# The last three down products of each feed-forward block kept in eight PSUM banks, and the norm behind them

**Trace summary.** The page is one execution under the profiler, slowest core; times in us unless marked ns, Lnnn a source line. Parts: engine busy times, 40 slices in busy tenths (PEclk is TensorE's granted clock), DMA queues, the critical chain, the costliest instruction groups (busy, mean ns, idle before and its releaser), DMA issues.

```text
span 2960.0 us, 38636 instructions
## 1 busy us (share of the span) xinstructions
PE 2747.2 (93%) x13699; PEld 2336.9 (79%) x13699; DVE 2228.0 (75%) x3561; ACT 960.8 (32%) x1254; POOL 406.3 (14%) x275
## 2 busy tenths in 40 slices
PE   4977789997999999899999997999999987999998
PEld 4663457897999999899999994888877832788886
DVE  5467745999899976688888877787886465478786
ACT  3221433343344433333333332222233254322222
POOL 0000000013122236433333330000000000000000
PEclk9986898999999999999999997999999998999998
DMA  5225001246777889999999980222222200122231
GB/s 218 93 94 194 32 29 59 86 183 218 260 298 295 299 327 358 352 343 344 349 345 345 352 311 36 86 92 99 92 79 100 86 15 1 50 102 97 92 107 50
DMA packets 158891, 515.53 MB, mean 174 GB/s; under 512 B 11728, under 2 KB 77648, under 8 KB 127056
## 3 DMA queue, kind: packets, MB, share of 16 engines
q1 hardware_dynamic: 109696, 326.62, 31.1%
q0 software_dynamic: 36864, 134.23, 12.4%
q10 hardware_dynamic: 12240, 53.48, 4.5%
HBM read 461.86 MB, written 52.43 MB: 174 GB/s over the span
## 4 chain that ended last, share of the span: by engine, by line
PE 68%; DVE 18%; DMA 7%; issue 3%; ACT 3%; POOL 1%; SPq 0%; DVEq 0%; ACTq 0%
PE ps L370 19%; PE ps L374 19%; PE ps L373 19%; DMA sb_rows<-u_rows,sb_row_at 4%; PE ps L1990 3%; DVE sb_wL L340 2%; PE ps L255 2%; DVE sb_rows L1262 1%; DMA sb_stage<-w_ada_l 1%; PE ps L2176 1%; DVE sb_stats L1654 1%; PE ps L1734 1%; PE ps L1923 1%; DVE sb_ada_sum L1125 1%; DMA sb_xT<-x_l 1%
## 5 line engine op out<-in xcount | busy, mean ns | idle before, releaser
L370 PE MATMUL ps<-sb_hL,sb_wH 128*128 128x512 f32 (+1 forms) x2240 | 839.1, 375 | 37.4 <-DVE sb_wL L340 16.6
L374 PE MATMUL ps<-sb_hH,sb_wH 128*128 128x512 f32 (+1 forms) x2240 | 820.7, 366 | 0.0
L373 PE MATMUL ps<-sb_hH,sb_wL 128*128 128x512 f32 (+1 forms) x2240 | 820.1, 366 | 0.0
L340 DVE TENSOR_TENSOR sb_wL<-sb_stage,sb_wH 128x2048 fp32r<-128x2048 f32 (+2 forms) x256 | 536.8, 2099 | 170.1 <-ACT sb_wH L335 169.3
L335 ACT ACTIVATE sb_wH<-sb_stage 128x2048 fp32r<-128x2048 f32 (+2 forms) x256 | 445.4, 1757 | 327.5 <-PE ps L370 196.9
L370 PEld LDWEIGHTS ps<-sb_hL,sb_wH 128*128 128x128 f32 x2240 | 423.4, 189 | 104.0 <-issue 26.2
L373 PEld LDWEIGHTS ps<-sb_hH,sb_wL 128*128 128x128 f32 x2240 | 423.6, 189 | 52.8 <-issue 5.7
L374 PEld LDWEIGHTS ps<-sb_hH,sb_wH 128*128 128x128 f32 x2240 | 423.0, 189 | 50.1
L370 PE MATMUL ps<-sb_waL,sb_wH 128*128 128x384 f32 x1024 | 345.5, 337 | 14.4 <-issue 11.1
L373 PE MATMUL ps<-sb_waH,sb_wL 128*128 128x384 f32 x1024 | 344.4, 336 | 0.0
L374 PE MATMUL ps<-sb_waH,sb_wH 128*128 128x384 f32 x1024 | 344.4, 336 | 0.0
(11 more groups left out here) (342 smaller groups left out, 3285.8 us busy)
## 6 DMA issues: line engine op xcount, KB each, us to landing
sb_stage<-u_l SPq DMA_DIRECT2D x64, 1024.0 KB, 5.7
sb_stage<-v_l SPq DMA_DIRECT2D x64, 1024.0 KB, 7.8
sb_stage<-up_l SPq DMA_DIRECT2D x44, 1024.0 KB, 4.7
g_scratch<-sb_ga ACTq DMA_DIRECT2D x64, 384.0 KB, 6.4
w_scratch<-sb_wst ACTq DMA_DIRECT2D x12, 2048.0 KB, 9.5
sb_wg<-w_scratch SPq DMA_DIRECT2D x32, 768.0 KB, 6.3
sb_scr<-g_scratch SPq DMA_DIRECT2D x64, 384.0 KB, 4.7
sb_stage<-down_l SPq DMA_DIRECT2D x44, 512.0 KB, 3.2
```

The costliest lines, as they stand in the source:

```text
L340: dve.tensor_tensor(wL[k % SLOTS][:, 0:n], stage[k % STAGES][:, 0:n], wH[k % SLOTS][:, 0:n], ALU.subtract).then_inc(w_split, 1)
L370: m = pe.matmul(dst, lh, rl, start=first, stop=False)
L373: pe.matmul(dst, ll, rh, start=False, stop=False)
L374: return pe.matmul(dst, lh, rh, start=False, stop=last)
```

**Starting point.**

- time, median of 3 runs (lowest, highest): 2960.33 us (2958.13 to 2962.42)
- time of the profiled execution, and its span: 2961.87 us, 2960.0 us
- TensorE matmul busy: 2747.2 us, 93%
- VectorE busy: 2228.0 us, 75%
- ScalarE busy: 960.8 us, 32%
- chain that ended last: TensorE, VectorE, DMA: 68%, 18%, 7%
- L1534, VectorE adds a down product to xT, x352: mean 684 ns
- L340, VectorE makes the low part of a weight chunk, x256: mean 2099 ns
- L335, ScalarE makes the high part of a weight chunk, x256: mean 1757 ns

**Task.**

```python
def _rms_norm(x, gain, eps=NORM_EPS):
    y = xf * lax.rsqrt(jnp.mean(xf * xf, axis=-1, keepdims=True) + eps)
    return y * gain

def _conv_ffn(x, w_up, conv_w, conv_b, w_down):
    g, u = jnp.split(x @ w_up, 2, axis=-1)
    gc = conv_b + conv_w[0] * g_before + conv_w[1] * g + conv_w[2] * g_after   # along the tokens
    return (gelu(gc) * u) @ w_down                # D_FF = 2816: 22 tiles of 128

for i in range(2):
    hn = _rms_norm(h, mix_norm[i])
    y = pool_mixer(hn) if i == 0 else diff_attention(hn)     # the second begins with hn @ w_qkv
    h = h + y
    h = h + _conv_ffn(_rms_norm(h, ffn_norm[i]), ...)
return _rms_norm(h, final_norm)
```

**Change tried.** The last three down products (n = 0, 1, 2 for hidden tiles 19, 20 and 21) accumulate in PSUM, output d in bank (4 + d) % 8, and VectorE adds each output to xT once. TensorE takes them in the order of `steps`. The last hidden tile gets buffers of its own. For mix1 and final2, ScalarE writes the eight squares to eight tiles, VectorE adds them to one, and TensorE sums that tile alone over the features. For mix1 the sums stand in four columns, as for final2; the low halves are made between the adds; the first two tiles of w_qkv are done side by side (`pair`) ahead of the norm's sum; the root comes back through a matmul (`spread_root`) behind the third tile, and the values take it from the columns.

```diff
+            lastH, lastL = (sb(n, [P, T], F32R, scope=s10) for n in ("lastH", "lastL"))
-        COLUMN = ("norm1", "norm2", "final2")
+        COLUMN = ('norm1', 'norm2', 'mix1', 'final2')
+        RUNNING = ('mix1', 'final2')
 # ScalarE, norm
-                    act.activation(scr[:, k % 2, :], src(k), ACT.Square).then_inc(s["sq"], 1)
+                    act.activation(square(k) if name in RUNNING else scr[:, k % 2, :], src(k),
+                                   ACT.Square).then_inc(s["sq"], 1)
...
+                if name == "mix1":
+                    for c in beside:
+                        split_hi_at(act, c)
+                    beside = ()
                 act.wait_ge(s["rec"], n_at(name, "rec") + 1)
...
             split_hi_at(act, C_QKV)
-            split_hi_at(act, C_QKV + 1)
             norm("mix1", lambda k: xT[:, k, :], KT, dstH=hH, dstL=hL,
-                 ready=(s_f["added"], KT * (FT - 1)))
+                 ready=(s_f["added"], KT * (FT - 3)), beside=(C_QKV + 1,))
             for t in range(16):
                 if t % 2 == 0:
                     split_hi_at(act, C_QKV + t // 2 + 2)
                 act.wait_ge(s_turn["proj"], 12 + t + 1)
-                act.activation(dqk[:, t, :], ps[:, t % 2, :], ACT.Copy).then_inc(s_turn["copied"], 1)
+                act.activation(dqk[:, t, :], ps[:, t % 2 + (4 if t < 2 else 0), :], ACT.Copy).then_inc(s_turn["copied"], 1)
 # VectorE
+            def running_sum(name, k):
+                dve.wait_ge(s_norm["sq"], n_at(name, "sq") + k + 1)
+                if k >= 2:
+                    dve.wait_ge(s_norm["sum"], n_at(name, "sum") + k - 1)
+                dve.tensor_tensor(square(0), square(0), square(k), ALU.add).then_inc(s_norm["sum"], 1)
...
-                ffn_dve(l, c, FT - 1, splits=1, has_o=False, beside=lambda d: ffn_add(l, FT - 2, d))
-                for s0 in (FT - 1, FT):
-                    ffn_dve(l, c, s0, has_a=False, splits=0)
+                ffn_dve(l, c, FT - 1, splits=1, has_o=False, own=True)
+            def last_add(l, d):
+                at = f_at(l, "o") + KT * (FT - 3) + d + 1
+                dve.wait_ge(s_f["o"], at)
+                dve.tensor_tensor(xT[:, d, :], xT[:, d, :], ps[:, (4 + d) % 8, :], ALU.add).then_inc(s_f["added"], 1)
+            def last_adds(l, beside):
+                dve.wait_ge(s_f["added"], f_at(l, "added") + KT * (FT - 3))
+                for d in range(KT):
+                    last_add(l, d)
+                    if d >= 1:
+                        beside(d - 1)
+                dve.wait_ge(s_f["added"], f_at(l, "added") + KT * (FT - 2))
+                beside(KT - 1)
...
             split_lo_at(dve, C_QKV)
+            last_adds(0, lambda d: folded_low("mix1", lambda k: xT[:, k, :], d, hL, hH))
             split_lo_at(dve, C_QKV + 1)
-            dve.wait_ge(s_f["added"], KT * FT)
-            norm("mix1", lambda k: xT[:, k, :], KT, dstL=hL, dstH=hH)
-            root = scr[:, 6, :].unsqueeze(1).broadcast_to([P, 2, T])
+            for k in range(1, KT):
+                running_sum("mix1", k)
+            norm_root("mix1", KT)
+            dve.wait_ge(s_norm["spread"], 5)
+            root = ps[:, column_banks("mix1")[1], :].unsqueeze(1).broadcast_to([P, 2, T])
...
-            dve.wait_ge(s_f["added"], f_at(1, "added") + KT * FT)
+            last_adds(1, lambda d: running_sum("final2", d) if d >= 1 else None)
             norm("final2", lambda k: xT[:, k, :], KT, dst=lambda k: xT[:, k, :])
 # TensorE, norm
+                if name in RUNNING:
+                    pe.wait_ge(s["sum"], n_at(name, "sum") + nkt - 1)
+                    m = token_sums(pe, column_banks(name)[0], square(0), tab[:, ONES, 0:1], True, True)
+                    m.then_inc(s["sum"], 1)
+                    return
+            def pair(k, dsts, done, arriving):
+                wh = wH[k % SLOTS][:, :].rearrange("p (k n) -> p k n", k=KT)
+                wl = wL[k % SLOTS][:, :].rearrange("p (k n) -> p k n", k=KT)
+                for q in range(KT):
+                    pe.wait_ge(*arriving(q))
+                    for j in range(2):
+                        cols = slice(j * P, (j + 1) * P)
+                        m = three(pe, dsts[j], wh[:, q, cols], wl[:, q, cols], hH[:, q, :], hL[:, q, :], q == 0,
+                                  q == KT - 1, j == 0 and q == 0)
+                        if q == KT - 1:
+                            m.then_inc(done, 1)
+            def last_downs(l, c):
+                s = s_f
+                begins = {(1, 2): 1, (2, KT - 1): 1, (0, 0): 1}
+                steps = [(0, d) for d in range(6)] + [(1, 0), (1, 1), (0, 6), (0, 7), (2, 0), (2, 1)]
+                for d in range(2, KT):
+                    steps += [(1, d), (2, d)]
+                for n, d in steps:
+                    k, fh, fl = c + 2 * FT - 3 + n, (faH[1], faH[0], lastH)[n], (faL[1], faL[0], lastL)[n]
+                    if d == 0:
+                        chunk(k)
+                        pe.wait_ge(s["lo"], f_at(l, "lo") + FT - 2 + n)
+                    if n == 0 and d < 4:
+                        pe.wait_ge(s["added"], f_at(l, "added") + KT * (FT - 4) + 5 + d)
+                    if n == 0 and d in (4, 6):
+                        pe.wait_ge(s["act"], f_at(l, "act") + FT - 1 + d // 6)
+                    cols = slice(d * P, (d + 1) * P)
+                    m = three(pe, ps[:, (4 + d) % 8, :], wH[k % SLOTS][:, cols], wL[k % SLOTS][:, cols], fh[:, :],
+                              fl[:, :], n == 0, n == 2, (n, d) in begins)
+                    if n == 2:
+                        m.then_inc(s["o"], 1)
...
-                for s0 in range(FT - 2, FT + 1):
-                    ffn_pe(l, c, s0, has_a=False, down=FT + s0 - 1)
+                last_downs(l, c)
...
-            norm("mix1", KT)
             for t in range(17):
...
-                    tile(C_QKV + t // 2, t % 2, ps[:, t % 2, :], s_turn["proj"], halves_of("mix1") if t == 0 else None)
+                    if t == 0:
+                        pair(C_QKV, (ps[:, 4, :], ps[:, 5, :]), s_turn["proj"], halves_of("mix1"))
+                        norm("mix1", KT)
+                    elif t >= 2:
+                        tile(C_QKV + t // 2, t % 2, ps[:, t % 2, :], s_turn["proj"])
                 if t >= 1:
                     pe.wait_ge(s_turn["copied"], 12 + t)
...
+                    if t == 1:
+                        pe.wait_ge(s_norm["rec"], n_at("mix1", "rec") + 1)
                     if t == 2:
-                        pe.wait_ge(s_norm["rec"], n_at("mix1", "rec") + 1)
+                        spread_root("mix1", scr[:, 6, :], column_banks("mix1")[1], 5)
                     pe.matmul(ps[:, 2 + (t - 1) % 2, :], tab[:, SWAP64, :], dqk[:, t - 1, :], start=True,
                               stop=True).then_inc(s_turn["perm"], 1)
...
-                if j == 0:
-                    pe.wait_ge(s_turn["roped"], 8 + 1)
-                    for q in range(TT):
-                        m = pe.matmul(ps[:, 6, q:q + 1], scr[0:1, 6, q * P:(q + 1) * P], tab[0:1, ONES, 0:1],
-                                      start=True, stop=True)
-                    m.then_inc(s_dv["root"], 1)
```

More of the change, by code:

```diff
@@ L244, in build, with square @@
                      "mix1": "mix1", "ffn1": "ffn1", "final2": "final"}
-        COLUMN = ("norm1", "norm2", "final2")
+        COLUMN = ('norm1', 'norm2', 'mix1', 'final2')
+        RUNNING = ('mix1', 'final2')
+        def square(k):
+            return scr[:, (5, 0, 1, 2, 3, 4, 7, 8)[k], :]
         def column_banks(name):
-            return (0, 1) if name == "final2" else (4, 6)
+            return {"final2": (0, 1), "mix1": (0, 6)}.get(name, (4, 6))
         def token_sums(pe, bank, sq, weights, first, last):
@@ L307, in f_at @@
         def f_at(l, what):
-            return l * FT * {"proj": 2, "o": KT, "added": KT}.get(what, 1)
-        s_dv = sems("dvals", "v", "copied", "root")
+            return l * {"proj": 2 * FT, "o": KT * (FT - 2), "added": KT * (FT - 2)}.get(what, FT)
+        s_dv = sems("dvals", "v", "copied")
         s_da = sems("diff", "lam", "scores", "negmax", "exp", "probs", "trans", "at", "o")
@@ L554, in norm @@
                         act.wait_ge(ready[0], ready[1] + (k // 2 * 2 + 2 if pairs else k + 1))
-                    if k >= 2:
+                    if k >= 2 and name not in RUNNING:
                         act.wait_ge(s["sum"], n_at(name, "sum") + k - 1)
-                    act.activation(scr[:, k % 2, :], src(k), ACT.Square).then_inc(s["sq"], 1)
+                    act.activation(square(k) if name in RUNNING else scr[:, k % 2, :], src(k),
+                                   ACT.Square).then_inc(s["sq"], 1)
                     if name in FOLDED and not late:
@@ L834, in _, with ffn_act @@
                 act.activation(colr[:, 2 + 5 * q, :], colr[:, 1 + 5 * q, :], ACT.Sqrt).then_inc(s_norm["root"], 1)
-            def ffn_act(l, c, s0, i=0, has_a=True, splits=2):
```

(51 more changed lines are left out.)

**Estimate beforehand.** TensorE was taken to set the time at both places; 8.7 us saved at the kernel's end and about 2.7 us around w_qkv sum to 11.4 us, so 2949 us, range 2944 to 2954.

**Effect.** About level: a run takes 0.39% less time than it did.

With the change the kernel took 2950.03 us (median of 7 runs, 2945.38 to 2961.11), beside 2962.42 us before (7 runs, 2958.13 to 2970.61): a ratio of 0.9961 with a 95% interval of 0.9945 to 0.9977. The profiled execution took 2950.03 us, with a span of 2948.2 us, 11.8 us shorter than before.

The account below looks back on a forecast made before the run.

Parts of the forecast that it names:

- The downs: Both FFNs: 24 down products take 16.8 us without waits; in the first, TensorE stands about 2 us.
- The end: End of the kernel: waits for adds go, 2.1 us; sums shrink from 9.64 to about 3 us; saved 8.7 us.
- w_qkv, the waits: Ahead of the third w_qkv tile: VectorE done near 2227.5, then about 6 us of TensorE idle in all.
- w_qkv, the third tile: Third tile of w_qkv starts near 2232.4 instead of 2238.33, 5.9 us earlier.
- w_qkv, the clock behind that: Around w_qkv's third tile: TensorE's clock falls once more, taking back 3.2 us.
- w_qkv, the saving: Around w_qkv: 5.9 us earlier less 3.2 us for the clock, saving about 2.7 us.
- The sum: Whole kernel: the savings at its end and around w_qkv add to 11.4 us, so 2949 us.
- The strongest way to a slower kernel: Behind mix1: VectorE falls behind the rotations, clock at half for four tiles, 22 us more, near 2968 us; slower: 0.03.

**Why the prediction was right, and where its terms were off.**

The time was forecast at 2949 us and came at 2950.03, inside the range. The main cause of the gain is the end of the kernel: from the first of the second FFN's last 24 down products to the end, 41.2 us became 33.3. With the sums of final2, the last norm, put back on TensorE that stretch took 40.7 us, so 7.4 of the 7.9 us come from summing the squares on VectorE beside the downs, with one group of sums on TensorE instead of eight: behind the last product this took 3.8 us, where the eight groups took 9.64 us before and 11.07 us when put back.

That split is for the order in which the parts were taken away; the running sum without accumulating was not run.

Point by point:

- The downs. The prediction took 16.8 us for 24 products without waits, and a stand of about 2 us in the first FFN until the last hidden tile frees its banks. Measured: 16.8 us in the second FFN; 18.26 us in the first, with a stand of 1.43 us, where it was 23.09 us before, 6.5 us of it at half the clock. The size was right, but not by the working given for it: 14 matmuls in 6.14 us at half the clock make 0.22 us a matmul and 15.8 us for 72.
- The end. It put last add, square, running add and one group of sums at about 3 us and the saving at 8.7 us; they took 3.8 us, and the saving was 7.9. The group of sums alone took 1.37 us, at a granted clock of 0.71 behind the wait.
- w_qkv, the waits. It forecast that VectorE would be done with the running adds near 2227.5 and TensorE would stand about 6 us in all; measured 2227.66, and 3.08 + 2.99 = 6.07 us. Right.
- w_qkv, the third tile. It forecast that this tile would start 5.9 us earlier. Counted from the first FFN's first of these 24 downs, it started 4.6 us earlier (38.30 us behind it instead of 42.89). Between the end of the first two tiles and this start its times leave 1.4 us beside the waits; the eight remaining sums and the first rotation (the matmul that swaps the halves of a tile for the rotary tables) took 1.52 + 1.09 = 2.6 us, and with the clock held by matmuls in the waits 0.9 + 0.6 us.
- w_qkv, the clock behind that. It forecast that the clock would fall once more and take back 3.2 us. From the third tile's start to the third rotation the kernel did take 3.2 us longer than before (15.45 against 12.24), but the two matmuls that spread the root are 0.86 us of it, which the sum had at nothing; with the clock held the same instructions took 13.08 us, so that the clock took 2.4 us here. That the 3.2 came out is luck.
- w_qkv, the saving. It forecast 2.7 us; 1.4 us were left at the third rotation and 1.9 at the first score matmul of the attention. The mechanism was right, and the sums, the rotation and the spreading behind the waits were sized too small.
- The sum. The two places give 7.9 + 1.9 = 9.8 us of the 11.4 forecast. That the total still came within about 1 us is helped by 2.0 us in stretches whose code did not change, and that is luck too.
- What it did not ask: whether the part around mix1, the norm ahead of w_qkv, earns anything by itself. It added the downs' saving and mix1's costs into one positive term. The downs of the first FFN gave 4.8 us, and 1.4 were left at the third rotation. With its sums, root and tile order put back and the downs left accumulating, the stretch from the first of these downs to the third rotation took 50.6 us, beside 53.75 us with the whole change and 52.7 us where final2's sums alone were put back: in these executions the rearranging cost 2 to 3 us. The last two have the same code in that stretch and differ by 1.05 us, so the size is rough.

What the rearranging cost is mostly the clock. In the place of 8.02 us of sums came 7.62 us of waits with the remaining sums between them, a gain of 0.4 us. Behind them the first rotation, the third tile and the spreading of the root took 10.19 us; with 25 matmuls whose result nobody reads put into the two waits, the granted clock stayed at 1.00 and the same instructions took 7.30 us, and the stretch 50.4 us. So the clock took back 2.9 us there, and the spreading, 0.86 us, came on top. With the clock held, the rearranged part was level with the old one at the third rotation (50.4 and 50.6 us) and 0.8 us ahead of it at the first score matmul.

The strongest way to a slower kernel, gaps that keep the clock down for four tiles because VectorE falls behind, did not come: VectorE stood 11.41 us until the root was spread, but was level with the rotations three tiles later, and TensorE had no wait there.

The Trainium skill, page "TensorE: Matmul & The Clock Gate", section "HAM oscillation — how this bites in real kernels", tells of a kernel in which waits for transfers between bursts of matmuls throttle TensorE, so that the next burst starts at the lower clock. The trace agrees, here with waits for VectorE and ScalarE: the first rotation behind the waits took 2.07 us, the next one 1.02 us. By "What's actually happening" on that page there are two levels, 1.2 and 2.4 GHz; the windows showed 0.50 and 1.00 and means between, where a window spans a change.

The whole-kernel times do not show the cost of mix1's part: with it put back the median was 2954.14 us (10 runs), beside 2950.03 (7 runs) with the whole change. Executions of one kernel spread over 12 to 24 us, and the first down began anywhere from 2191 to 2205 us after the start.

**What to carry to other kernels.**

Work taken off the engine that sets the pace is worth only what its next instruction comes earlier: eight sums behind the last product gave 7.4 us at the end of the kernel, where a chain of short steps replaced them, and cost 2 to 3 us in the traces ahead of a busy stretch, where two waits replaced them and the matmuls behind them ran at a lower clock. When a change has parts, put each back alone and read the stretch between two fixed instructions, since the whole time can scatter by more than a part is worth. Where TensorE has to wait, as here twice for 3 us, price the clock of the matmuls behind the wait as well, and count the small instructions that a new arrangement brings with it: here two matmuls, 0.86 us.

**What the runs showed of the hardware that was not expected.**

The granted clock fell while TensorE counted as busy. In the kernel before, under the 64 matmuls of one column that make final2's sums, the windows show 3.82 us at 1.00 and then 5.82 us busy of 5.90 at a mean clock of 0.56. With these sums put back behind accumulating downs it was 7.25 us busy of 7.30 at 0.50.

```profile
2937.68:2941.50 3.82, 3.82 (x36) 3.82 (x34) 0.88 (x2) 1.94 (x4) 0.00 (x0) 1.00 0.00 0
2941.50:2947.40 5.90, 5.82 (x32) 5.74 (x31) 0.00 (x0) 3.12 (x4) 0.00 (x0) 0.56 0.00 0
```

When the clock falls also differs between executions of the same instructions. With the same two waits (3.08 and 2.99 us, to the hundredth) the eight sums between them took 1.52 us in one execution and 1.05 us in another, and behind them the rotation with the third tile and the spreading 10.19 and 9.62 us.
